# A two-layer decoder trunk: the last two heads of each output projection taken block by block, and the last layer's in two halves of the tokens

## The chip, the cores and the metric

One core of one Trainium2 chip. The metric is the device time of one execution in microseconds (us); lower is better. In the profile PE is TensorE (matmuls), PEld its weight loads, DVE VectorE, ACT ScalarE, POOL GpSimd, and SP SyncE, which issues nearly all DMAs.

## The reference

Input x is 512 tokens by 1024 features, f32. Two pre-norm residual layers run on it and a final norm ends it:

```
for layer in (0, 1):
    u = rmsnorm(h, norm_g[layer])
    h = h + mixer(u)          # layer 0: selected sparse attention; layer 1: dilated attention
out = rmsnorm(h, final_g)     # h * rsqrt(mean(h*h) + eps) * g
mixer: q, k, v, z, ... = u @ w_in ; o = attention(q, k, v) ; return (o * silu(z)) @ w_out
```

Both mixers have 16 heads of width 128 (an inner width of 2048). The output projection is therefore a sum over 16 heads: y[feature block m] = sum over heads t of w_out[t, m]^T o[t], with 8 feature blocks of 128.

## The kernel before

Everything is held turned: features on the 128 partitions, the 512 tokens along the free axis. An f32 operand is split into a rounded part "hi" and a remainder "lo", and each f32 product is three matmuls (hi x hi, hi x lo, lo x hi).

**Weights.** They come in 139 tiles of 128 x 1024, in the order of use. SP loads a tile into one of two raw buffers, ACT rounds it (`w_hi`, L468), POOL subtracts (`w_lo`, L997). There are three slots (`SLOTS`) for split tiles: ACT may overwrite the slot of tile g-3 only when PE has finished with it, which PE tells by the counter `tile_done` (L466). The tiles of layer 0's output projection are `G_OUT[0]` to `G_OUT[0]+15`; the next 64 tiles, from `G_B` on, are layer 1's projections, four for each head (query, key, value, gate), and the last 16 its output projection.

**Order.** Each engine runs its own list in order, written out by hand; engines meet at counting semaphores. An instruction that waits holds back everything behind it on its engine.

**Output projection** (`out_projection`, L350). For each head t, PE goes over the eight PSUM banks in the order `M_ORDER` = 0, 1, 2, 3, 4, 6, 7, 5 with three matmuls of 512 columns per bank. The gated head outputs are split by ACT (`split_o`, L533) and DVE (L828) into two alternating buffers. During head 15, each bank is finished one after the other (`y_done`).

**Between the layers** (`norm(1)` on ACT, L474, and on DVE, L667). For each bank in that order DVE adds it to `h` (L673), ACT makes `u_hi` = h times gain (L471) and the square of h (L483), DVE makes `u_lo` (L683), and POOL sums the squares (L1007). Behind them on ACT stand the splits of tiles `G_B+2` and `G_B+3`, and ahead of them, at the end of `out_projections(0)`, that of tile `G_B+1`. PE starts the query projection of head 0 step by step as `u_lo` comes, then sums the squares over the partitions with a matmul by ones (`sum_squares`, L239), and goes on with the key and value projections; the scale 1/rms is applied after the matmuls. ACT takes the root, DVE inverts it (L968), scales the tables, and makes q and k (`first_rope`, `rope`). Then PE turns v, computes head 0's scores (`scores`, L314) and only then its gate projection.

**Start of layer 1's output projection.** In `head_b(16)` ACT's list is: split of tile `G_OUT[1]+1`, v, `split_o(1, 0)`, `probs_hi`, the gate's silu. DVE's is: v, `split_o(1, 0)`, `probs_lo`. PE's is: turn the probabilities, the last two steps of the gate projection (tile `G_OUT[1]-1`), the last head's `output` (L340), the output projection.

**The end.** Banks are added to h, squared into `last_square`; POOL sums five of the eight squares, PE sums the rest with 128 x 1 matmuls (L250), ACT takes the root of four columns, DVE inverts it and builds four diagonal blocks (L700), PE spreads them over the partitions (`spread`, L258), DVE scales six feature blocks and POOL two (L1109, L1111), and SP stores eight blocks of 128 x 512 in order (L232).

Of the kernel before, what the change touches and what calls it, by code (L numbers as in the profile page):

```python
# [12 lines left out]
P = 128  # L13
# [31 lines left out]
SLOTS = 3  # L45
# [5 lines left out]
BANK[2], BANK[3] = 0, 6  # L51
TURN = [BANK[:n].count(BANK[n]) for n in range(PROJECTIONS)]
# [10 lines left out]
M_ORDER = (0, 1, 2, 3, 4, 6, 7, 5)  # L63
POOL_OUT = (2, 5)
SQUARES = 3
POOL_SQUARES = 5
# [10 lines left out]
def build(nc, xT, x_rows, gains, weights, rope_tables, dilated_bias, causal_bias, ident_in, outT):  # L77
    with ExitStack() as ctx:
# [16 lines left out]
        square = sb("square", [P, SQUARES, SEQ])  # L95
# [37 lines left out]
        last_square = gated[:, 0:KT, :]  # L133
# [3 lines left out]
        o_lo = sb("o_lo", [P, 2, SEQ], F32R)  # L137

# [14 lines left out]
        ones_ready, squares_ready, squares_added = sem("ones_ready"), sem("squares_ready"), sem("squares_added")  # L153
# [10 lines left out]
        bank_read = {b: sem(f"bank_read{b}") for b in (0, 1, 6)}  # L164
# [36 lines left out]
        def _(sp):  # L201
# [25 lines left out]
            for at, m in enumerate(M_ORDER):  # L227
                if at in POOL_OUT:
                    sp.wait_ge(out_pool, POOL_OUT.index(at) + 1)
                else:  # L230
                    sp.wait_ge(out_dve, at + 1 - sum(p < at for p in POOL_OUT))
                sp.dma_start(outT[m * P:(m + 1) * P, :], h[:, m, :]).then_inc(out_stored, 16)  # L232
            sp.wait_ge(out_stored, 16 * KT)

        @block.tensor
        def _(pe):
# [4 lines left out]
            def sum_last_squares():  # L241
                for at in range(POOL_SQUARES, KT + 1):
                    if at < KT:
                        pe.wait_ge(squares_ready, KT + at + 1)
                        of = last_square[:, at, :]
                    else:
                        pe.wait_ge(squares_added, KT - 1 + POOL_SQUARES - 1)
                        of = square_sum[:, :]
                    for i in range(QB):
                        last = pe.matmul(ps[:, 0, i:i + 1], of[:, i * P:(i + 1) * P], ones[:, 0:1],  # L250
                                         start=(at == POOL_SQUARES and i == 0), stop=(at == KT and i == QB - 1))
                last.then_inc(sum_done, 1)
                spread(1, 2 * QB)
# [95 lines left out]

            def out_projection(layer, t):  # L350
                g = G_OUT[layer] + t
                wait_for_tile(pe, g)
                pe.wait_ge(o_lo_ready, layer * HEADS + t + 1)
                for m in M_ORDER:
                    if t == 0 and m < 2:
# [4 lines left out]
                    blk, first, final = slice(m * P, (m + 1) * P), t == 0, t == HEADS - 1  # L360
                    pe.matmul(ps[:, m, :], w_hi[:, g % SLOTS, blk], o_hi[:, t % 2, :], start=first, stop=False)  # L361
                    pe.matmul(ps[:, m, :], w_hi[:, g % SLOTS, blk], o_lo[:, t % 2, :], start=False, stop=False)  # L362
                    last = pe.matmul(ps[:, m, :], w_lo[:, g % SLOTS, blk], o_hi[:, t % 2, :], start=False, stop=final)  # L363
                    if m == M_ORDER[-1]:
                        last.then_inc(tile_done, 1)
                    elif final:
                        last.then_inc(y_done, 1)

# [16 lines left out]

            def head_b(hd):
                new, attend, last_new = hd < HEADS, hd > 0, hd == HEADS - 1
                n, tile = HEADS + hd - 1, G_B + 4 * hd
                if attend and new:
                    scores(n, 0, R_B + 2 * hd - 1)  # L390
                    project(tile - 1)
                if not new:
                    project(tile - 1, range(0, 2))
                    turn_v(tile - 2)
                    project(tile - 1, range(2, 6))
                if new:
# [782 lines left out]
```

## Time and profile before

| | before |
|---|---|
| three timed runs | 993.38 us median (992.07 to 996.82) |
| the profiled execution's own time | 990.09 us |
| its span, first to last instruction | 988.3 us |
| PE busy | 953.0 us, 96% |
| DVE, ACT, POOL busy | 582.1, 437.0, 501.4 us |
| mean granted TensorE clock | 0.987 of full speed |

The busy times are sums over the whole span. With PE busy 96% of it, the time can only change where PE stands still: at the beginning, between the layers (437 to 463 us), and after its last product (970 to 988 us). A new gap anywhere else shows in full.

### The profile page before, as it was taken

The page shows a single profiled execution, that of the slowest core. Times are in us where ns is not written, and L with a number is a line of the kernel's source. Part 1 is how long each engine was busy: PE and PEld are TensorE (multiplying, and loading weights), DVE is VectorE, ACT ScalarE, POOL GpSimd, SP SyncE. Part 2 cuts the span into 40 slices and gives each one's busy share as a digit, 9 for nine tenths or more (in the row PEclk, how much of TensorE's full clock was granted, in tenths as well). Part 3 has the DMA queues.
Part 4 walks back from the last instruction along what each step waited for, and adds up shares of the span by engine and source line. Part 5 has one row for each costly group of instructions (what it writes and reads, how often), then busy time and mean ns, then how long its engine had stood idle before and what let it go on. Part 6 is the DMA issues. An engine that isn't in the chain of part 4 may idle for free.

```text
span 988.3 us, 12365 instructions
## 1 busy us (share of the span) xinstructions
PE 953.0 (96%) x4629; PEld 803.8 (81%) x4629; DVE 582.1 (59%) x1028; ACT 437.0 (44%) x766; POOL 501.4 (51%) x355
## 2 busy tenths in 40 slices
PE   5799999999999999988999999999999999999995
PEld 4698888788888888866888888888888888888884
DVE  6588887756657554567555545445555555455444
ACT  5375323445445533254444454444444444542322
POOL 1665444555555534457445545545455455544433
PEclk9899999999999999999999999999999999999996
DMA  8222222211111213222122122222222221222312
GB/s 315 85 95 76 86 96 97 77 52 43 65 43 43 65 64 107 86 86 86 65 86 86 64 86 74 75 85 65 86 79 71 86 86 64 86 64 86 107 43 86
DMA packets 23964, 81.43 MB, mean 82 GB/s; under 512 B 2784, under 2 KB 3040, under 8 KB 23904
## 3 DMA queue, kind: packets, MB, share of 16 engines
q1 hardware_dynamic: 23616, 80.36, 24.2%
q8 instruction: 37, 0.61, 0.2%
q10 hardware_dynamic: 288, 0.27, 0.1%
q14 instruction: 23, 0.19, 0.1%
HBM read 78.52 MB, written 2.10 MB: 82 GB/s over the span
## 4 chain that ended last, share of the span: by engine, by line
PE 91%; DVE 5%; POOL 1%; ACT 1%; issue 1%; DMA 0%; POOLq 0%; DVEq 0%; ACTq 0%
PE ps L265 19%; PE ps L267 18%; PE ps L266 18%; PE ps L361 6%; PE ps L363 6%; PE ps L362 6%; PE ps L337 4%; PE ps L323 2%; PE ps L324 2%; PE ps L347 2%; PE ps L346 2%; PE ps L322 2%; PE ps L345 2%; DVE u_lo L683 1%; PE ps L304 1%; PE ps L305 1%
## 5 line engine op out<-in xcount | busy, mean ns | idle before, releaser
L997 POOL TENSOR_TENSOR w_lo<-w_raw,w_hi 128x1024 fp32r<-128x1024 f32 x137 | 330.8, 2415 | 344.5 <-ACT w_hi L468 343.6
L265 PE MATMUL ps<-u_hi,w_hi 128*128 128x512 f32 (+1 forms) x856 | 338.7, 396 | 19.9 <-DVE u_lo L683 11.2
L267 PE MATMUL ps<-u_hi,w_lo 128*128 128x512 f32 (+1 forms) x856 | 332.9, 389 | 0.0
L266 PE MATMUL ps<-u_lo,w_hi 128*128 128x512 f32 (+1 forms) x856 | 332.6, 389 | 0.0
L468 ACT ACTIVATE w_hi<-w_raw 128x1024 fp32r<-128x1024 f32 x138 | 146.3, 1060 | 251.6 <-PE ps L267 137.3
L265 PEld LDWEIGHTS ps<-u_hi,w_hi 128*128 128x128 f32 x856 | 162.6, 190 | 52.7 <-issue 11.1
L267 PEld LDWEIGHTS ps<-u_hi,w_lo 128*128 128x128 f32 x856 | 162.3, 190 | 31.7
L266 PEld LDWEIGHTS ps<-u_lo,w_hi 128*128 128x128 f32 x856 | 162.8, 190 | 29.2 <-issue 0.5
L830 DVE TENSOR_TENSOR o_lo<-gated,o_hi 128x512 fp32r<-128x512 f32 x32 | 76.5, 2390 | 84.8 <-ACT o_hi L537 84.8
L740 DVE TENSOR_TENSOR by_sin<-ps,scaled 64x512 f32<-64x512 f32 x96 | 66.1, 688 | 90.3 <-PE ps L267 89.2
L361 PE MATMUL ps<-o_hi,w_hi 128*128 128x512 f32 x256 | 101.0, 394 | 0.0
L363 PE MATMUL ps<-o_hi,w_lo 128*128 128x512 f32 x256 | 100.4, 392 | 0.0
L362 PE MATMUL ps<-o_lo,w_hi 128*128 128x512 f32 x256 | 99.3, 388 | 0.0
L1029 POOL TENSOR_SCALAR probs<-probs,inv_den 128x512 f32<-128x512 f32 (+3 forms) x128 | 66.1, 539 | 48.4 <-DVE inv_den L809 48.4
L814 DVE TENSOR_TENSOR pT_lo<-ps,pT_hi 128x384 fp32r<-128x384 f32 (+1 forms) x96 | 51.6, 590 | 49.7 <-ACT pT_hi L530 49.7
L524 ACT ACTIVATE probs<-neg_s,neg_max 128x512 f32<-128x512 f32 (+3 forms) x128 | 70.6, 554 | 22.6 <-DVE neg_max L802 22.6
L745 DVE TENSOR_TENSOR rotated<-by_cos,by_sin 128x512 f32<-128x512 f32 x48 | 75.5, 1574 | 1.6
L530 ACT ACTIVATE pT_hi<-ps 128x384 fp32r<-128x384 f32 (+1 forms) x96 | 43.3, 524 | 48.5 <-PE ps L337 48.5
L363 PEld LDWEIGHTS ps<-o_hi,w_lo 128*128 128x128 f32 x256 | 48.1, 188 | 11.3
L362 PEld LDWEIGHTS ps<-o_lo,w_hi 128*128 128x128 f32 x256 | 48.1, 188 | 10.7
L361 PEld LDWEIGHTS ps<-o_hi,w_hi 128*128 128x128 f32 x256 | 48.1, 188 | 9.5
L1012 POOL TENSOR_TENSOR q_lo<-rotated,q_hi 128x512 fp32r<-128x512 f32 x32 | 42.1, 1316 | 23.2 <-ACT q_hi L490 23.2
(121 smaller groups left out, 1163.6 us busy)
## 6 DMA issues: line engine op xcount, KB each, us to landing
w_raw<-weights SPq DMA_DIRECT2D x138, 512.0 KB, 3.2
gated<-x_rows SPq DMA_DIRECT2D x4, 512.0 KB, 9.0
outT<-h SPq DMA_DIRECT2D x8, 256.0 KB, 2.2
h<-x_turned SPq DMA_DIRECT2D x7, 256.0 KB, 6.2
table<-rope_tables SPq DMA_DIRECT2D x2, 512.0 KB, 9.5
w_raw<-weights SPq DMA_DIRECT2D x2, 256.0 KB, 4.0
h<-x_turned ACTq DMA_DIRECT2D x1, 256.0 KB, 3.9
bias_b<-dilated_bias SPq DMA_DIRECT2D x1, 256.0 KB, 11.7
```

The source lines that it names most:

```text
L265: pe.matmul(out, w_hi[:, g % SLOTS, blk], u_hi[:, k, tokens], start=(at == 0), stop=False)
L266: pe.matmul(out, w_hi[:, g % SLOTS, blk], u_lo[:, k, tokens], start=False, stop=False)
L267: last = pe.matmul(out, w_lo[:, g % SLOTS, blk], u_hi[:, k, tokens], start=False, stop=(at == KT - 1))
L361: pe.matmul(ps[:, m, :], w_hi[:, g % SLOTS, blk], o_hi[:, t % 2, :], start=first, stop=False)
L362: pe.matmul(ps[:, m, :], w_hi[:, g % SLOTS, blk], o_lo[:, t % 2, :], start=False, stop=False)
L363: last = pe.matmul(ps[:, m, :], w_lo[:, g % SLOTS, blk], o_hi[:, t % 2, :], start=False, stop=final)
L468: act.activation(w_hi[:, g % SLOTS, :], w_raw[:, g % 2, :], ACT.Copy).then_inc(w_hi_ready, 1)
L524: act.activation(probs[:, cols], neg_s[:, cols], ACT.Exp, bias=neg_max[:, i:i + 1], scale=-1.0, accum_out=den[:, i:i + 1]).then_inc(exp_do ...
L740: dve.tensor_tensor(by_sin[out, :], ps[other, BANK[n], :], scaled[other, 1, :], ALU.mult)
L745: dve.tensor_tensor(rotated[:, r % 2, :], by_cos[:, :], by_sin[:, :], ALU.add).then_inc(rotated_ready, 1)
L830: dve.tensor_tensor(o_lo[:, t % 2, :], gated[:, t, :], o_hi[:, t % 2, :].bitcast(F32), ALU.subtract).then_inc(o_lo_ready, 1)
L997: pool.tensor_tensor(w_lo[:, g % SLOTS, :], w_raw[:, g % 2, :], w_hi[:, g % SLOTS, :].bitcast(F32), ALU.subtract).then_inc(w_lo_ready, 1)
```

## The change

1. Both output projections run 14 heads as before, and then heads 14 and 15 together, bank by bank. A third buffer for the split head outputs is laid over `k_hi` and `k_lo`.
2. ACT's `split_o` of head t waits for `tile_done` at `G_OUT + max(t - 2, 0)` where it was `G_OUT + t - 1`.
3. Between the layers all eight squares have their own buffer (in `gated`), and DVE adds them, behind its last `u_lo`, where POOL had added them.
4. PE's order in layer 1's first head: the sum of squares after four steps of the key projection; the gate projection before the first scores, in PSUM bank 7.
5. At the end, layer 1's first 14 heads are added to h in full width; heads 14 and 15 then run for tokens 0 to 255 and again for 256 to 511. The final norm of the first half (squares, sum by POOL, root, diagonals, spread) stands among the products of the second, and its output is scaled and stored first. There are 16 stores of 128 x 256.

```diff
+BANK[N_B + 3] = 7
-POOL_SQUARES = 5
+POOL_SQUARES = 6
+HALVES = (slice(0, SEQ // 2), slice(SEQ // 2, SEQ))
+SUM_BANKS, SPREAD_BANKS = (0, 2), (1, 3)
-        last_square = gated[:, 0:KT, :]
+        square = gated[:, 0:KT, :]
+        o_his = [o_hi[:, 0, :], o_hi[:, 1, :], k_hi[:, :]]
+        o_los = [o_lo[:, 0, :], o_lo[:, 1, :], k_lo[:, :]]
...
 # PE
+            def sum_last_squares(half):
+                added = KT if half == 0 else POOL_SQUARES
+                pe.wait_ge(residual_ready, 3 * KT + SUM_BANKS[half] + 1)
+                for at in range(added, KT + 1):
+                    if at < KT:
+                        pe.wait_ge(squares_ready, (1 + half) * KT + at + 1)
+                        of = square[:, at, :]
+                    else:
+                        pe.wait_ge(last_added, half * (KT - 1) + added - 1)
+                        of = square_sum[:, :]
...
+            def spread_last(half):
+                pe.wait_ge(diagonal_ready, QB + (half + 1) * QB // 2)
...
+            def last_out_projections(layer, tokens, ends):
+                for at, m in enumerate(M_ORDER):
+                    if layer:
+                        pe.wait_ge(residual_ready, (2 if ends else 1) * KT + at + 1)
+                    last = out_block(layer, HEADS - 2, m, tokens, layer == 1, False)
+                    if ends and m == M_ORDER[-1]:
+                        last.then_inc(tile_done, 1)
+                    last = out_block(layer, HEADS - 1, m, tokens, False, True)
+                    if ends and m == M_ORDER[-1]:
+                        last.then_inc(tile_done, 1)
+                    else:
+                        last.then_inc(y_done, 1)
...
+                    if layer and m == M_ORDER[4]:
+                        sum_last_squares(0)
+                    if layer and m == M_ORDER[6]:
+                        spread_last(0)
...
+            def first_head_b():
+                project(G_B, u_after=KT)
+                project(G_B + 1, range(0, 4))
+                sum_squares()
+                project(G_B + 1, range(4, KT))
+                project(G_B + 2)
+                project(G_B + 3)
+                turn_v(G_B + 2)
...
 # ACT
             def split_o(layer, t):
                 act.wait_ge(gated_ready, layer * HEADS + t + 1)
-                act.wait_ge(tile_done, G_OUT[layer] + t - 1)
-                act.activation(o_hi[:, t % 2, :], gated[:, t, :], ACT.Copy).then_inc(o_hi_ready, 1)
+                act.wait_ge(tile_done, G_OUT[layer] + max(t - 2, 0))
+                act.activation(o_his[t % 3], gated[:, t, :], ACT.Copy).then_inc(o_hi_ready, 1)
...
                 for t in range(HEADS):
                     if G_OUT[layer] + t + 2 < TILES:
                         split_w(G_OUT[layer] + t + 2)
-                    if t < HEADS - 1:
-                        split_o(layer, t + 1)
+                    if t < HEADS - 2:
+                        split_o(layer, t + 2)
...
+            def last_norm(half):
+                for at, m in enumerate(M_ORDER):
+                    act.wait_ge(residual_ready, (2 + half) * KT + at + 1)
+                    tokens = HALVES[half]
+                    act.activation(square[:, at, tokens], h[:, m, tokens], ACT.Square).then_inc(squares_ready, 1)
+                    if half and at == 5:
+                        last_root(0)
...
 # DVE, norm(): behind the last u_part
+                for at in range(1, KT):
+                    dve.wait_ge(squares_ready, at + 1)
+                    if at > 1:
+                        dve.wait_ge(squares_added, at - 1)
+                    dve.tensor_tensor(square_sum[:, :], square[:, 0, :] if at == 1 else square_sum[:, :],
+                                      square[:, at, :], ALU.add).then_inc(squares_added, 1)
...
 # DVE, the end (behind the full-width additions of 14 heads)
+            for at in range(KT):
+                last_residual(0, at)
+            for at in range(KT - 1):
+                last_residual(1, at)
+                if at == 5:
+                    last_inverse(0)
+            last_residual(1, KT - 1)
+            for at in range(KT):
+                last_scale(0, at)
+                if at == 4:
+                    last_inverse(1)
...
 # POOL
-            add_squares(1)
             split_w(G_B + 2)
             split_w(G_B + 3)
...
-            add_squares(2)
+            add_squares(0)
+            add_squares(1)
```

## Rows read from the trace of the kernel before

**Rows 1.** The page: busy times of PE, and shares of the chain that ended last.
```profile
PE 953.0 (96%) x4629; PEld 803.8 (81%) x4629; DVE 582.1 (59%) x1028; ACT 437.0 (44%) x766; POOL 501.4 (51%) x355
...
PE 91%; DVE 5%; POOL 1%; ACT 1%; issue 1%; DMA 0%; POOLq 0%; DVEq 0%; ACTq 0%
```

**Rows 2.** Timeline of ACT between the layers: start, duration (us), line, [idle before <- releaser].
```profile
432.11 1.06 ACT L468 ACTIVATE w_hi<-w_raw 128x1024 fp32r<-128x1024 f32 x1 [3.91 <-PE ps L363]
...
434.48 0.72 ACT L471 ACTIVATE u_hi<-h,gain 128x512 fp32r<-128x512 f32 x1
```

**Rows 3.** Timeline of DVE and POOL between the layers; last, DVE's groups by form (mean ns).
```profile
436.75 0.73 DVE L683 SCALAR_TENSOR_TENSOR u_lo<-h,gain,u_hi 128x512 fp32r<-128x512 f32 x1
...
438.00 1.19 DVE L683 SCALAR_TENSOR_TENSOR u_lo<-h,gain,u_hi 128x512 fp32r<-128x512 f32 x1
...
438.79 1.55 POOL L1007 TENSOR_TENSOR square_sum<-square_sum,square 128x512 f32<-128x512 f32 x1
...
439.72 1.17 DVE L683 SCALAR_TENSOR_TENSOR u_lo<-h,gain,u_hi 128x512 fp32r<-128x512 f32 x1
...
458.04 2.40 POOL L997 TENSOR_TENSOR w_lo<-w_raw,w_hi 128x1024 fp32r<-128x1024 f32 x1
459.08 1.90 DVE L745 TENSOR_TENSOR rotated<-by_cos,by_sin 128x512 f32<-128x512 f32 x1
...
L705 DVE TENSOR_TENSOR scaled<-table,rstd 128x512 f32<-128x512 f32 x4 | 2.6, 680 | 0.0
```

**Rows 4.** Timeline of PE between the layers.
```profile
437.34 0.40 PE L265 MATMUL ps<-u_hi,w_hi 128*128 128x512 f32 x1
...
447.74 0.50 PE L265 MATMUL ps<-u_hi,w_hi 128*128 128x512 f32 x1 [0.73 <-DVE u_lo L683]
...
448.88 1.12 PE L239 MATMUL ps<-square_sum,ones 128*128 128x512 f32 x2 [0.18 <-POOL square_sum L1007]
...
463.04 0.50 PE L322 MATMUL ps<-k_hi,q_hi 128*128 128x512 f32 x1 [0.67 <-POOL k_lo L1012]
```

**Rows 5.** Timeline of PE after its long idle time near the start; a window behind it (sixth value PEclk).
```profile
39.95 0.80 PE L265 MATMUL ps<-u_hi,w_hi 128*128 128x512 f32 x1 [5.28 <-DVE by_cos L756]
...
40.00:45.00 5.00, 5.00 (x14) 3.99 (x15) 4.04 (x7) 2.11 (x3) 4.84 (x3) 0.59 0.36 108
```

**Rows 6.** Timeline of ACT and PE at the start of layer 1's output projection.
```profile
875.73 0.62 ACT L537 ACTIVATE o_hi<-gated 128x512 fp32r<-128x512 f32 x1
...
880.04 0.39 PE L267 MATMUL ps<-u_hi,w_lo 128*128 128x512 f32 x1
880.27 0.39 PE L345 MATMUL ps<-pT_hi,v_hi 128*128 128x512 f32 x1
```

**Rows 7.** Timeline of PE: matmuls of 256 columns, and the one behind them.
```profile
881.50 0.28 PE L345 MATMUL ps<-pT_hi,v_hi 128*128 128x256 f32 x1
...
881.86 0.22 PE L345 MATMUL ps<-pT_hi,v_hi 128*128 128x128 f32 x1
```

**Rows 8.** Timeline of the end; last, a DVE group of 256 columns (mean ns).
```profile
965.49 5.50 DVE L673 TENSOR_TENSOR h<-ps,h 128x512 f32<-128x512 f32 x8 [4.76 <-PE ps L363]
...
969.06 4.11 POOL L1007 TENSOR_TENSOR square_sum<-square_sum,gated 128x512 f32<-128x512 f32 x3
...
969.87 0.40 PE L363 MATMUL ps<-o_hi,w_lo 128*128 128x512 f32 x1
...
973.52 1.85 PE L250 MATMUL ps<-ones,square_sum 128*128 128x1 f32 x8
...
976.84 2.08 PE L258 MATMUL ps<-square_sum,ones 128*128 128x512 f32 x2 [1.47 <-DVE square_sum L700]
...
983.77 0.69 POOL L1111 TENSOR_SCALAR h<-h,gain 128x512 f32<-128x512 f32 x1
...
984.49 1.32 SPq L232 DMA_DIRECT2D outT<-h  x3
...
L802 DVE CUSTOM_DVE_ANT_0 neg_s<-ps,bias_b 128x256 f32<-128x256 f32 x16 | 6.7, 421 | 0.0
```

More of the change, by code:

```diff
@@ L226, in _ @@
                 load_tile(g)
[L227 to L233, printed above, removed]
+            for half, tokens in enumerate(HALVES):
+                for at, m in enumerate(M_ORDER):
+                    if half and at in POOL_OUT:
+                        sp.wait_ge(out_pool, POOL_OUT.index(at) + 1)
+                    elif half:
+                        sp.wait_ge(out_dve, KT + at + 1 - sum(p < at for p in POOL_OUT))
+                    else:
+                        sp.wait_ge(out_dve, at + 1)
+                    sp.dma_start(outT[m * P:(m + 1) * P, tokens], h[:, m, tokens]).then_inc(out_stored, 16)
+            sp.wait_ge(out_stored, 16 * 2 * KT)
         @block.tensor
@@ L359, in out_projection @@
                         pe.wait_ge(gated_ready, (layer + 1) * HEADS)
[L360 to L364, printed above, removed]
+                    end = layer == 1 and t == HEADS - 3
+                    last = out_block(layer, t, m, ALL, t == 0, end)
+                    if end and m != M_ORDER[-1]:
+                        last.then_inc(y_done, 1)
[6 more added lines that the diff above has]
+                    if ends and m == M_ORDER[-1]:
                         last.then_inc(tile_done, 1)
-                    elif final:
+                    last = out_block(layer, HEADS - 1, m, tokens, False, True)
+                    if ends and m == M_ORDER[-1]:
+                        last.then_inc(tile_done, 1)
+                    else:
                         last.then_inc(y_done, 1)
+                    if not ends:
+                        continue
+                    if layer and m == M_ORDER[4]:
+                        sum_last_squares(0)
+                    if layer and m == M_ORDER[6]:
+                        spread_last(0)
             def head_a(hd):
@@ L648, in _ @@
             head_a(HEADS + 2)
+            split_o(0, 1)
             out_projections(0)
             act.preload_act_table(ACT.Sqrt)
-            norm(1)
+            norm()
             split_w(G_B + 2)
@@ L696, in inverse_of_rows, with diagonal @@
                 dve.reciprocal(inv_turned[:, :], root_turned[:, :]).then_inc(inv_turned_ready, 1)
-            def diagonal():
-                for i in range(QB):
+            def diagonal(blocks):
+                for i in blocks:
                     dve.tensor_scalar(square_sum[:, i * P:(i + 1) * P], ident[:, :], inv_turned[:, i:i + 1], None,
@@ L906, in _ @@
             dve.wait_ge(inv_turned_ready, 1)
-            diagonal()
+            diagonal(range(QB))
             dve.wait_ge(spread_done, 1)
@@ L964, in _ @@
                 split_o(0, t)
-            norm(1)
+            norm()
             first_rope()
```

202 lines of the change are left out of this document (121 added, 81 removed).

## The prediction

> **What bounds the kernel now.** I read the page first: PE is busy 953.0 of 988.3 us and holds 91% of the chain that ended last [rows 1]. So an edit pays only where PE stands still, and costs wherever it opens a gap. Then, engine by engine, the timelines of the three places that the change touches. Between the layers PE starts layer 1's query projection at 437.34, but its last step waits for u_lo until 447.74, the sum of squares runs at 448.88 and head 0's scores wait for k_lo until 463.04 [rows 4]. At the end the last product starts at 969.87, POOL's last product runs to 984.46 (983.77 + 0.69), and the span ends at 988.3 with the stores [rows 8]. The third place is the start of layer 1's output projection, where PE goes from the gate projection straight to the last head's output (880.04, 880.27) [rows 6].
>
> **Part 1, u between the layers: +1.7 us.** The pair of heads takes the same 48 products of 512 columns, 0.23 apart (880.04, 880.27 [rows 6]); it starts 11.0 us before 437.34, at 426.3, and finishes its first bank after six of them, at 427.7, where head 15 alone finished it at 432.5 (three after 431.8). So DVE can add early. ACT can't follow. Its list has the split of tile G_B+1 ahead of the norm; that needs the slot of head 14's tile. Before, head 14 ended a whole head before the end: the split ran at 432.11, after waiting 3.91 us for PE, and the first u_hi at 434.48 [rows 2]. Bank by bank, head 14 gives up its tile with its last bank, three products before the end of the pair: 4.8 us later (21 x 0.23). So the split starts at 436.9 and the first u_hi at 439.3. Behind the waiting split are the table load, all u_hi and all squares; DVE waits for them before its second u_lo, PE before its first step.
> From there the chain is quicker, since POOL has no squares to add. A u_lo beside POOL's addition takes 1.17 us, an undisturbed one 0.73 [rows 3]: POOL's 1.55 us from 438.79 ends at 440.34 and DVE's from 439.72 at 440.89, the undisturbed time less 0.18 behind it. POOL and DVE exclude each other on operations with two SBUF inputs. A bank's round (addition to h, u_lo) falls from 1.72 (438.00 to 439.72) to 1.25 us (436.75 to 438.00, before POOL's operations took hold). The first u_lo has to let POOL end the split of G_B+1 (436.9 + 1.1 + 2.4 = 440.4) and ends at 441.0; six rounds and the last u_lo follow, and ACT's last u_hi just ahead of it: 449.4. PE's last step of the query projection moves from 447.74 to 449.45.
>
> **Part 2, the squares on DVE: +3.5 us, and +1.8 us of clock.** The seven additions start at 449.4, each with two SBUF inputs: 0.68 us alone (the group of L705 [rows 3]), 0.72 with the wait for the one before. But ACT, after its last square, splits G_B+2 at 449.1 and G_B+3 at 450.5, and POOL's two subtractions of 2.4 us fall among them. The row of such a collision: L745 at 459.08 took 1.90 us behind a POOL operation of 2.40 begun at 458.04 [rows 3]. Two additions fit before POOL starts, one between its two operations, four behind: 7 x 0.72 + 2 x 2.3 less some overlap = 9.2 us, to 458.6. Bounds: 5.0 us if nothing collides, 9.8 if all is serial; I take 9.2, by that row.
> PE is in order and meets the sum after the query projection (450.25) and twelve products of the key projection (2.7 us): it stands from 453.0 to 458.6, 5.6 us. Its cover, the rest of the key projection, is queued behind the wait. The work ahead of the scores from there is the sum 1.0, the other twelve products 2.7, value and gate projections 10.9 (48 x 0.227), turning v 0.5: 473.7 at full clock. Before, the scores started at 463.04 and the gate projection (5.4 us) came behind, so the like point is 468.5: +5.2 in all, of which 1.7 is part 1. The remaining 3.5 is the stall less what the reordering gives back: the old wait for k_lo (some 2 us from 460.8) is now covered, since k is ready 1 us before PE asks (from the end of the sum to k_lo it took 13.1 us, 449.9 to 463.0 [rows 4], so from 459.6 to about 472.7).
> The clock: after 5.28 us without work PE restarted at 39.95 with products 0.43 us apart, and the window 40 to 45 shows a granted clock of 0.59, that is some four us at 1.2 GHz and the rest at 2.4 [rows 5]. A stall of 5.6 us is as long. Four us at half speed lose 2 us; bounds 0 and 2.2 us; I take 1.8, since the sum itself, f32, is part of it (2.08 us at the low clock [rows 8] against 1.12 [rows 4]). Parts 1 and 2 together: +7.0.
>
> **Part 3, split_o(1, 0): +2.3 us.** For t = 0 the new wait is for one more tile: layer 1's last gate projection. Before, ACT made this o_hi at 875.73, while PE was busy with that projection [rows 6]. Now it waits for PE's product of 880.04 (ends 880.43), which PE issues only after turning the probabilities. Queued behind it on ACT is the rounding of these probabilities, on DVE the o_lo and their remainders, and PE's `output` needs them. From 880.5: o_hi 0.62, o_lo 0.68, first remainder 0.69, with hand-overs 882.5, where PE started at 880.27. Bounds 1.5 (engines overlap fully) and 2.8. In layer 0 the new wait comes behind the rounding of the probabilities, and PE has the last head's `output` (1.9 us, 880.27 to 882.1 in layer 1 [rows 6, 7]) to do before it needs this o_lo, 1.4 us away: nothing.
>
> **Part 4, the end: -2.3 us.** Halves: 96 products of 256 columns. Three of them took 0.36 us (881.50 to 881.86), 0.12 each [rows 7]: 11.5 us against 48 x 0.23 = 11.0, +0.5. They start where the pair would, 969.87 + 0.23 - 11.0 = 959.1; a bank of a half is 0.72. DVE is free for 4.76 us before its additions [rows 8], which hides the eight full-width ones.
> The first half's sum needs seven POOL additions. At 512 columns one takes 1.37 (4.11 / 3) [rows 8]; at 256, with a fixed part, I take 0.8 (bounds 0.69 and 1.37): 5.6 us from about 964.1 to 969.7, while PE is there at 968.5: a wait of 1.2 (968.5 is 13 banks on). The four small f32 passes: 0.6 to 0.9 (1.85 / 8 each [rows 8]). ACT takes this root only behind the square of the second half's sixth bank, so behind that bank (971.1) come its addition and square (1.0 with hand-overs) and root, inverse and two diagonals (the 1.47 us that PE waited before the spread [rows 8], less two diagonals, 1.0 to 1.1): 973.2, where PE is ready at 971.8: a wait of 1.4; the spread of half width 0.5. The last product ends at 970.1 + 0.5 + 1.2 + 0.7 + 1.4 + 0.5 = 974.4.
> Behind it: last addition and square 1.0 (a half-width DVE operation is 0.42 [rows 8]), the rest of the sum 1.3, root, inverse and diagonals 1.0, spread 1.1 at the low clock (half of 2.08), then a scaled block, the copy and POOL's two blocks, 5.5 us at full width (978.92 to 984.46) and about 3.4 at half: 982.2. Before, 984.46. Three stores are issued behind it in 1.32 us [rows 8], as before, and the half-size last one lands no later than a full one. So -2.3. Bounds: +1 (POOL's half addition as long as a full one, which lengthens the first wait) and -5 (neither wait happens).
> Of the halves' price the Trainium skill says otherwise ("TensorE: Matmul & The Clock Gate", Back-to-back issue gap): N/2.4 + 2.5 ns at full clock, an estimate of 109 ns for 256 columns and 216 for 512, by which the halves would add only 0.1 us. This trace disagrees: it shows 120 and 230, and the sum goes by them.
>
> **Sum.** 7.0 + 2.3 - 2.3 = +7.0 us on 990.09, the profiled execution's own time (span and 1.8 around it): 997.1. The timed runs' median is 3.3 above that execution; a difference carries over, 993.38 + 7.0 = 1000.4.
>
> **Rivals.**
> *The stall in the middle is small.* If additions and POOL's splits don't meet, or share, the additions end at 454.4, PE waits 1.4 and the clock stays; part 2 becomes -0.7. Sum: 1.7 - 0.7 + 2.3 - 2.3 = +1.0, 994.4. For it: the order depends on some 0.1 us at 450.2. Against: the last square exists only at 449.2, the additions would need 5 us from there, and nothing but PE's own tiles keeps ACT from splitting at 449.1 and 450.5.
> *The faster one: PE goes straight through from 437.34.* Place: ACT's queue at the end of layer 0's projection. If the first u_hi starts before about 432, all u_lo are ready by PE's pace, the sum starts at 445.5 and k_lo is there 14.1 us later, at 459.6, with PE's other work done by 457.0; the like point falls from 468.5 to 459.6: -8.9, with parts 3 and 4 cancelling 984.5. It decides when ACT isn't held by tile G_B+1. For it: that is the only thing in ACT's list in the way. Against: the wait of 3.91 us on PE that the same instruction already shows [rows 2].
> *The end gives nothing.* If PE's clock falls in its two waits, the second half's products run at half speed (0.21 us more each for a 256-column pair) and the waits lengthen: the end costs +1 to +2, sum about +11, 1004. Against: neither wait is a third as long as the idle time of rows 5.
>
> **How the numbers follow.** Forecast 1000.4, chance 0.63; its own range, from the bounds of parts 2 to 4, is 997 to 1003.5, and about 0.06 of it lies within 0.5% (up to 998.35). Small stall 0.2, straight through 0.09, nothing at the end 0.08. Within 0.5% (5 us, about what a measurement of this kernel can tell from no change): 0.2 + 0.06 = 0.26. Faster: 0.09. Slower: 0.57 + 0.08 = 0.65. The range reaches down into the small stall and up to the last rival: 994.5 to 1004.
>
> **What would show it.** Right: ACT's split of G_B+1 at about 436.9 with the first u_hi 2.4 us behind; seven DVE additions of which two last about 2.5 us; PE idle over 5 us in the key projection with products 0.43 us apart after it; PE idle some 2 us before head 31's output; waits of PE near the fifth and seventh bank of the second half; a last product near 974.4 + 9.3. Wrong: u_hi beside the pair of heads, a sum of squares before 455, or a clock of 1.0 after the stall.

## The result, and the profile after

| | before | after |
|---|---|---|
| timed runs, median | 992.73 us (991.42 to 996.82, 4 runs) | 1003.88 us (1002.98 to 1006.2, 4 runs) |
| ratio to before | | 1.0109, 95% interval 1.0074 to 1.0144 |
| the profiled execution, and its span | 990.09, 988.3 us | 1003.15, 1001.3 us |
| mean granted TensorE clock | 0.987 | 0.980 |

The 993.38 us from which the forecast was made is the median of three of these four runs of the kernel before. Slower by 1.1%, some 11 us; predicted were 7.0, and the time lies just inside the upper end of the range (1004.0). PE is busy 956.8 us [rows 1: 953.0], but the span grew by 13.0: most of it is PE standing still. The page of the changed kernel, busy times and chain:

```profile
PE 956.8 (96%) x4663; PEld 807.8 (81%) x4663; DVE 590.6 (59%) x1060; ACT 437.9 (44%) x775; POOL 491.8 (49%) x356
...
PE 90%; DVE 4%; ACT 2%; POOL 1%; DMA 1%; issue 1%; SPq 1%; DVEq 0%; POOLq 0%; ACTq 0%
```

To find where, I cut each profile at the same four products of PE, read from its timeline: A, the first product behind the long wait for `by_cos` near the start; C, the last product of layer 0's output projections; E, the first product of layer 1's; and the end of the span. The same cuts serve for every experiment below.

| us, one profile each | A | A to C | C to E | E to end | span |
|---|---|---|---|---|---|
| before | 39.95 | 397.16 | 445.03 | 106.16 | 988.3 |
| before, second profile | 43.02 | 396.99 | 445.05 | 105.14 | 990.2 |
| before, wait at the start (b3) | 39.59 | 397.19 | 448.23 | 105.99 | 991.0 |
| **after** | 42.88 | 397.73 | 454.33 | 106.36 | 1001.3 |
| e1 ScalarE not held | 42.98 | 397.95 | 447.24 | 106.43 | 994.6 |
| e2 GpSimd waits | 44.20 | 397.86 | 448.75 | 105.89 | 996.7 |
| e3 `split_o` a tile sooner | 42.30 | 398.69 | 452.72 | 106.39 | 1000.1 |
| e4 own buffer | 42.32 | 397.39 | 454.44 | 105.95 | 1000.1 |
| e5 wait at the start | 40.32 | 399.04 | 454.76 | 106.38 | 1000.5 |
| e6 PE sums more | 42.39 | 399.11 | 456.52 | 103.78 | 1001.8 |
| e7 all edits | 40.72 | 397.67 | 438.41 | 101.20 | 978.0 |
| e8 e7, old end | 40.69 | 397.75 | 438.45 | 105.11 | 982.0 |
| e9 e7, two queues | 40.01 | 397.57 | 438.45 | 100.37 | 976.4 |

Of the 13.0 us, 2.9 lie ahead of A, where nothing was changed (e5, b2 and b3 below). The other 10.1 are +0.57 (A to C), +9.30 (C to E) and +0.20 (E to the end). A difference of a microsecond or two in one cell need not be the edit's: e3, e5 and e6 are 1 to 1.4 us longer from A to C at the same code, e6 with a granted clock of 0.50 from 44 to 48 us where the changed kernel shows 0.76. From C to E e6 is 2.2 us longer at the same code (0.50 from 464 to 468 where the changed kernel shows 0.78), and the kernel before differs by 1.0 us from E to the end in its own two profiles. So verdicts rest on the median and on the rows of the stretch together.

Between the layers, ACT first, as in [rows 2]: start, duration, and in brackets the idle time and its releaser.

```profile
440.41 1.06 ACT L535 ACTIVATE w_hi<-w_raw 128x1024 fp32r<-128x1024 f32 x1 [9.31 <-PE ps L377]
441.48 1.28 ACT L727 ACT_TABLE_LOAD   x1
442.78 0.72 ACT L538 ACTIVATE u_hi<-h,gain 128x512 fp32r<-128x512 f32 x1
```

ACT stood 9.31 us for tile G_B+1's slot, and everything else is queued behind that split. Then DVE and POOL, as in [rows 3]:

```profile
452.80 0.69 DVE L761 TENSOR_TENSOR square_sum<-gated 128x512 f32<-128x512 f32 x1
453.59 8.64 DVE L761 TENSOR_TENSOR square_sum<-square_sum,gated 128x512 f32<-128x512 f32 x6
...
453.64 5.65 POOL L1118 TENSOR_TENSOR w_lo<-w_raw,w_hi 128x1024 fp32r<-128x1024 f32 x2 [9.76 <-ACT w_hi L535]
```

Six additions, 0.69 us for the first alone, take 8.64, because POOL's two splits lie among them. PE, as in [rows 4], waits for both:

```profile
440.61 0.39 PE L377 MATMUL ps<-o_hi,w_lo 128*128 128x512 f32 x1
444.58 0.47 PE L285 MATMUL ps<-u_hi,w_hi 128*128 128x512 f32 x1 [3.58 <-DVE u_lo L792]
...
462.29 2.07 PE L249 MATMUL ps<-square_sum,ones 128*128 128x512 f32 x2 [5.66 <-DVE square_sum L761]
...
478.87 0.47 PE L342 MATMUL ps<-k_hi,q_hi 128*128 128x512 f32 x1
```

The clock falls after both waits, to 1.2 GHz. The first fall costs nothing: the last step of the query projection starts at 452.94, at u_lo's pace, as forecast (449.45 and the profile's shift of 3.5). Windows of the same stretch; PEclk is the value behind POOL's:

```profile
444.00:448.00 4.00, 3.27 (x8) 2.17 (x9) 4.00 (x7) 3.97 (x8) 0.00 (x0) 0.66 0.40 131
...
460.00:464.00 4.00, 1.71 (x3) 0.83 (x3) 3.73 (x6) 0.00 (x0) 0.00 (x0) 0.50 0.44 131
464.00:468.00 4.00, 4.00 (x15) 3.15 (x14) 3.94 (x3) 1.97 (x2) 0.00 (x0) 0.78 0.00 0
```

Ahead of layer 1's output projection, as in [rows 6]: ACT's o_hi now waits for PE's last gate product, and PE for what is queued behind it.

```profile
890.97 0.63 ACT L613 ACTIVATE o_hi<-gated 128x512 fp32r<-128x512 f32 x1 [4.70 <-PE ps L287]
...
890.48 0.40 PE L287 MATMUL ps<-u_hi,w_lo 128*128 128x512 f32 x1
892.98 0.49 PE L365 MATMUL ps<-pT_hi,v_hi 128*128 128x512 f32 x1 [2.11 <-DVE pT_lo L923]
```

The end, as in [rows 8]: PE's two waits inside the second half, the last product, the last spread and POOL's last product.

```profile
983.34 0.58 PE L264 MATMUL ps<-ones,square_sum 128*128 128x1 f32 x4 [1.81 <-POOL square_sum L1128]
986.82 1.22 PE L272 MATMUL ps<-square_sum,ones 128*128 128x256 f32 x2 [0.80 <-DVE square_sum L809]
988.91 0.41 PE L377 MATMUL ps<-o_hi,w_lo 128*128 128x256 f32 x1
...
993.23 1.22 PE L272 MATMUL ps<-square_sum,ones 128*128 128x256 f32 x2 [1.07 <-DVE square_sum L809]
...
997.54 0.48 POOL L1235 TENSOR_SCALAR h<-h,gain 128x256 f32<-128x256 f32 x1
```

Behind the first of these waits the clock falls, so the rest of the products and the whole last norm run at 1.2 GHz:

```profile
982.00:984.00 2.00, 0.66 (x6) 0.69 (x7) 0.00 (x0) 0.42 (x1) 1.73 (x3) 1.00 0.00 0
984.00:986.00 2.00, 2.00 (x12) 1.73 (x11) 0.59 (x2) 0.57 (x2) 1.70 (x3) 0.65 0.00 0
986.00:988.00 2.00, 1.21 (x4) 1.00 (x4) 1.06 (x4) 0.42 (x1) 1.21 (x2) 0.50 0.00 0
```

### The profile page after: what moved, and what is told of

It reads as the page before. It is cut to its first block, busy times and chain, and to the rows that moved or that the text cites. A ratio compares the mean times of both kernels' runs of the same rounds, so it can differ in the third digit from the quotient of the medians.

```text
span 1001.3 us, 12494 instructions
## 1 busy us (share of the span) xinstructions
PE 956.8 (96%) x4663; PEld 807.8 (81%) x4663; DVE 590.6 (59%) x1060; ACT 437.9 (44%) x775; POOL 491.8 (49%) x356
## 4 chain that ended last, share of the span: by engine, by line
PE 90%; DVE 4%; ACT 2%; POOL 1%; DMA 1%; issue 1%; SPq 1%; DVEq 0%; POOLq 0%; ACTq 0%
PE ps L285 18%; PE ps L287 18%; PE ps L286 18%; PE ps L377 6%; PE ps L375 6%; PE ps L376 6%; PE ps L357 4%; PE ps L343 2%; PE ps L344 2%; PE ps L367 2%; PE ps L342 2%; PE ps L366 2%; PE ps L365 2%; DMA gated<-x_rows 1%; PE ps L324 1%; DVE square_sum L761 1%
## 5 line engine op out<-in xcount | busy, mean ns | idle before, releaser
L939 DVE TENSOR_TENSOR o_lo<-gated,o_hi 128x512 fp32r<-128x512 f32 x22 | 47.3, 2150 | 58.6 <-ACT o_hi L613 58.6
L377 PE MATMUL ps<-o_hi,w_lo 128*128 128x512 f32 (+1 forms) x184 | 70.8, 385 | 0.0
L375 PE MATMUL ps<-o_hi,w_hi 128*128 128x512 f32 (+1 forms) x184 | 70.2, 382 | 0.3 <-DVE z_f L826 0.3
L376 PE MATMUL ps<-o_lo,w_hi 128*128 128x512 f32 (+1 forms) x184 | 70.5, 383 | 0.0
L826 DVE TENSOR_TENSOR z_f<-ps,rstd 128x512 f32<-128x512 f32 x32 | 22.0, 688 | 50.0 <-PE ps L287 50.0
L342 PE MATMUL ps<-k_hi,q_hi 128*128 128x512 f32 (+3 forms) x128 | 42.3, 330 | 2.2 <-POOL q_lo L1134 1.2
L566 ACT ACTIVATE q_hi<-rotated 128x512 fp32r<-128x512 f32 x32 | 20.3, 633 | 54.2 <-DVE rotated L854 51.4
```

What stands on the lines that cost most here:

```text
L375: pe.matmul(out, w_hi[:, g % SLOTS, blk], hi[:, tokens], start=first, stop=False)
L376: pe.matmul(out, w_hi[:, g % SLOTS, blk], lo[:, tokens], start=False, stop=False)
L377: return pe.matmul(out, w_lo[:, g % SLOTS, blk], hi[:, tokens], start=False, stop=final)
```

## The experiments

The first four were run together with the kernel before (992.27 us). e4, whose median is within 0.4 us of the changed kernel's, also serves as its stand-in there. "Below the changed kernel" compares medians of different batches; where the ratios to before say something else, it is said.

**e1: ScalarE splits tile G_B+1 late, so that it isn't held.** Rival: the additions bound the stretch.

```
 def norm():                                  # ScalarE
     for at, m in enumerate(M_ORDER):
+        if at == KT - 1:
+            split_w(G_B + 1)
 def out_projections(layer):
-    for t in range(HEADS):
+    for t in range(HEADS if layer else HEADS - 1):
```

> The changed kernel, with one move: ScalarE splits tile G_B+1 of the weights of layer 1's first head in the norm, ahead of its last bank's products, and no longer at the end of layer 0's projections. My theory (ScalarE stands for the split while the last head's products run, so the mask, its squares and the small halves of the output come late): the first big half of the output between the layers is written 7 to 9 us sooner after the last projection product than the 2.2 us of the changed kernel, never mind the sign: the table load and the first half no longer wait for the weights' tile, TensorE's 3.6 us of standing shrinks to under 1 us, and layer 1's scores come about 4 us sooner, up to 7 if the pause at the sum shrinks too: 997 to 1000 us against 1003.9. The rival (the additions on VectorE and GpSimd bound the stretch and ScalarE's hold lies beside them) expects at most 1.5 us: 1002.4 or more, with TensorE still waiting over 5 us for the sum of squares.

Measured: 996.38 us, ratio to before 1.0042 (1.0029 to 1.0054); 7.5 below the changed kernel. C to E fell by 7.1. The first u_hi is ready before the projection's end, PE goes on at full clock, and the additions begin 7 us sooner, at 445.85. But they collide as before: 9.6 us, and PE's wait for the sum stays. ACT, DVE and the list of PE's waits in e1:

```profile
430.36 1.06 ACT L535 ACTIVATE w_hi<-w_raw 128x1024 fp32r<-128x1024 f32 x1 [3.91 <-PE ps L377]
431.43 1.28 ACT L729 ACT_TABLE_LOAD   x1
432.73 0.73 ACT L538 ACTIVATE u_hi<-h,gain 128x512 fp32r<-128x512 f32 x1
```

```profile
445.85 2.88 DVE L763 TENSOR_TENSOR square_sum<-gated 128x512 f32<-128x512 f32 x1
448.83 6.62 DVE L763 TENSOR_TENSOR square_sum<-square_sum,gated 128x512 f32<-128x512 f32 x6
```

```profile
PE ps L249 <- DVE square_sum L763: 5.8, 1, 5.8
```

The rival falls on the size of the gain, though PE does still wait over 5 us for the sum, as it expected. Two forecasts were too small: the first u_hi (the expectation's "first big half") stands 8.2 us ahead of the projection's last product, 10.4 sooner than in the changed kernel and not 7 to 9, and the time is 0.6 below the range. e1 also shows that the hold and the collision are two separate costs.

**e2: GpSimd's two splits wait for the additions.** Rival: the chain of additions alone is long enough.

```
     out_projections(0)                       # GpSimd
+    pool.wait_ge(squares_added, KT - 1)
     split_w(G_B + 2)
     split_w(G_B + 3)
```

> The changed kernel, with one wait more: GpSimd splits tiles G_B+2 and G_B+3 of the weights only after VectorE has added the squares of the banks. My theory (VectorE's additions are held up by GpSimd's two splits, 8.6 us for the last six of them and the small halves): they take about 5 us, TensorE's wait for the sum falls from 5.7 us to about 1.5, its clock stays up more, and the time falls by 4.4 to 6 us, to 998 to 999.5. The rival (the chain of dependent additions alone is what TensorE waits for, or the splits put off then come late for the products that read them) expects 1 us or less, or a loss: 1003 or more, with the 5.7 us gone to a wait for the weights' small halves.

Measured: 998.51 us, ratio 1.006 (1.0048 to 1.0073); 5.4 below. As the theory has it: six additions in 4.67 us, a wait of 1.7, and no fall of the clock behind it (1.00 from 460 to 464, where the changed kernel has 0.50). DVE, the waits and the window in e2:

```profile
455.03 4.67 DVE L761 TENSOR_TENSOR square_sum<-square_sum,gated 128x512 f32<-128x512 f32 x6
```

```profile
PE ps L249 <- DVE square_sum L761: 1.7, 1, 1.7
```

```profile
460.00:464.00 4.00, 4.00 (x17) 2.95 (x17) 3.94 (x5) 1.97 (x2) 4.00 (x2) 1.00 0.20 51
```

**e3: `split_o` for t = 0 as before.**

```
-    act.wait_ge(tile_done, G_OUT[layer] + max(t - 2, 0))
+    act.wait_ge(tile_done, G_OUT[layer] + max(t - 2, 0) - (t == 0))
```

> The changed kernel, with the split of the attention's output for the first half of the tokens waiting for one tile of products fewer, as in the kernel before. My theory (the one tile more leaves TensorE with nothing to run while ScalarE and VectorE make the operands of the next projection's first products): the 2.1 us wait at the head of layer 1's output projection goes, and the 0.3 us at layer 0's too: 2.3 to 2.8 us less, 1001.1 to 1001.6. The rival (the operands' splits are late in any case, and the wait only changes its name) expects the same time as the changed kernel, 1003.4 or more, with a wait of 2 us at the same products.

(The edit concerns head 0's output, all of its tokens, and not a first half of the tokens.)

Measured: 1001.57 us, ratio 1.0086 (1.0072 to 1.01); 2.3 below, as the theory says. From the last gate product to E it takes 2.10 us, where the changed kernel takes 4.46; C to E as a whole fell by 1.61 only, since the granted clock between the layers was lower in this profile (0.54 from 464 to 468 for 0.78). The o_hi is made at 887.30, while PE is still in the gate projection, whose last product is followed at once by the last head's output. PE in e3:

```profile
891.61 0.39 PE L287 MATMUL ps<-u_hi,w_lo 128*128 128x512 f32 x1
891.84 0.39 PE L365 MATMUL ps<-pT_hi,v_hi 128*128 128x512 f32 x1
```

The changed kernel's 0.3 us wait for `z_f` ahead of layer 0's projection is gone as well.

**e4: the third buffer in memory of its own.** In the changed kernel's timeline, eight banks of a head whose operands lie in the keys' memory, first and last, then two neighbouring banks of the next head:

```profile
413.18 0.40 PE L375 MATMUL ps<-k_hi,w_hi 128*128 128x512 f32 x1
...
418.09 0.40 PE L375 MATMUL ps<-k_hi,w_hi 128*128 128x512 f32 x1
...
418.79 0.39 PE L375 MATMUL ps<-o_hi,w_hi 128*128 128x512 f32 x1
419.48 0.39 PE L375 MATMUL ps<-o_hi,w_hi 128*128 128x512 f32 x1
```

A bank of three products is 0.70 us apart there ((418.09 - 413.18) / 7) and 0.69 elsewhere.

```
-    o_hi = sb("o_hi", [P, 2, SEQ], F32R)
+    o_hi = sb("o_hi", [P, 3, SEQ], F32R)
     ...
-    o_his = [o_hi[:, 0, :], o_hi[:, 1, :], k_hi[:, :]]
+    o_his = [o_hi[:, 0, :], o_hi[:, 1, :], o_hi[:, 2, :]]
```

> The changed kernel, with the third buffer of the attention's output in memory of its own and not in that of the keys' halves. The trace of the changed kernel shows the output projections' products 0.233 us apart where their operands lie in the keys' memory and 0.229 elsewhere, 0.5 us a layer. Theory (where the operands lie makes the difference): every head's products 5.49 us a head, about 1 us in all, 1002.9. Rival (another cause, such as the writes of three buffers beside the products): the 0.233 stays with the same heads, 1003.9.

Measured: 1004.21 us, ratio 1.0119 (1.0102 to 1.0135): no gain in the median, which can't tell 1 us. The profiles can: layer 0's output projection, first to last product, takes 87.74 us against 88.26, and the other profiles agree, 88.24 to 88.27 in all six with the buffer in the keys' memory, 87.72 to 87.74 in all seven without. In layer 1 the full-width heads take 76.97 for 77.41. The 48 products of 256 columns that follow go the other way, 5.54 us for 5.43. The place costs 0.5 us in layer 0 and 0.4 in layer 1; why, no run shows.

**e5, b2 and b3: the start.** A is late, at 42.3 to 44.2 us, in the changed kernel's profile and in those of e1 to e4 and e6. Near 36 us DVE's first rotated index head and POOL's split of a weights tile are due at the same time. In the changed kernel DVE comes 0.01 us later and takes 2.74 us for an operation that takes 0.56 in the kernel before's first profile, where both start at 36.05 and POOL's split takes 2.77 for 2.34. DVE and POOL there:

```profile
36.80 2.74 DVE L876 TENSOR_TENSOR rotated<-by_cos,by_sin 128x384 f32<-128x384 f32 x1
...
36.79 2.34 POOL L1118 TENSOR_TENSOR w_lo<-w_raw,w_hi 128x1024 fp32r<-128x1024 f32 x1
```

e5 is the changed kernel, b3 the kernel before, each with this line; b2 is the kernel before as it is:

```
+    pool.wait_ge(rotated_ready, R_IQ + 1)    # GpSimd
     split_w(4, moved=R_IQ)
```

> The changed kernel, with one wait more at its start, far from the change: GpSimd begins the split of the fourth weights tile after VectorE's first rotated index head. In all five profiles of the changed kind GpSimd's split begins 0.01 us before that rotation, which then takes 2.74 us where the kernel before shows 0.56, and the projections after the spread begin at 42.3 to 44.2 us against 39.95. Theory (a coin's fall between the two engines, dear if GpSimd is first): the rotation takes 0.56, these projections begin 2.2 us sooner, the median falls by up to 2.2 us to 1001.7, and all runs lie closer together. Rival (GpSimd's split, begun later, is then what TensorE or VectorE waits for): no gain, 1003.9 or more.

> The kernel before, unchanged, for a second profile of its start. If which of the two engines comes first there is chance, it may show either the 0.56 us rotation with projections from 39.95 us or the 2.74 us one with projections 2 us later; if it belongs to the change, it shows 0.56 again.

> The kernel before with the wait at the start alone (GpSimd's split of the fourth weights tile behind the first rotated index head). If the fall of that coin costs both kernels alike: 0.5 to 2.2 us less than before, 989.6 to 991.3, the projections after the spread from 40 to 41 us. That is then the kernel before with which the one of all edits (979.7, ratio 0.9875) has to be compared for the worth of the block by block order. Rival (the kernel before falls on the good side nearly always): no difference.

e5: 1001.81 us, ratio 1.0101 (1.0086 to 1.0116), 2.1 below the changed kernel by the medians, 0.8 by the ratios, whose intervals overlap; so the profile has to show it, and it does: the rotation takes 0.56 again and A is at 40.32. But its times lie no closer together (1000.83 to 1004.47): other chance remains. b2 tells whether the change causes the loss. The kernel before, in its second profile, shows the same one:

```profile
36.94 2.74 DVE L767 TENSOR_TENSOR rotated<-by_cos,by_sin 128x384 f32<-128x384 f32 x1
...
36.93 2.34 POOL L997 TENSOR_TENSOR w_lo<-w_raw,w_hi 128x1024 fp32r<-128x1024 f32 x1
```

So the kernel before has the loss too, and there it is chance. Whether the changed kernel ever escapes it isn't shown: all six profiles of it without the new wait have it. b3: 990.38 us, ratio 0.9986 (0.9977 to 0.9995): the coin costs the kernel before 1.4 us on the average of the ratio. b3's profile shows a second coin: C to E is 3.2 us longer at the same code. PE waits some 0.7 us before each of the last steps of the query projection, as in [rows 4], and this time the clock fell there. The window 444 to 448 in b3, then in the first profile of before:

```profile
444.00:448.00 4.00, 3.89 (x8) 2.16 (x8) 3.35 (x3) 2.34 (x4) 3.71 (x3) 0.50 0.00 0
```

```profile
444.00:448.00 4.00, 2.18 (x7) 1.23 (x8) 3.69 (x4) 2.67 (x4) 3.71 (x3) 1.00 0.00 0
```

The fall itself makes the sum of squares only 0.3 us later, counted from C. Most of the 3.2 us comes behind it: DVE reaches `rotated` later and meets POOL's split of a weights tile, 2.49 us for the 0.85 of the first profile of before, and PE waits 2.29 for v_f where it waited 0.78. Then the clock falls again (0.63 from 464 to 468). DVE and PE in b3:

```profile
451.22 2.49 DVE L728 TENSOR_TENSOR rotated<-by_cos,by_sin 128x512 f32<-128x512 f32 x1
...
463.60 1.11 PE L311 MATMUL ps<-ident,v_f 128*128 128x128 f32 x4 [2.29 <-DVE v_f L710]
```

**e6: at the end TensorE sums three of the first half's squares itself.**

```
-POOL_SQUARES = 6
+FIRST_SQUARES, POOL_SQUARES = 5, 6
     ...
-    added = KT if half == 0 else POOL_SQUARES
+    added = POOL_SQUARES if half else FIRST_SQUARES
```

> The changed kernel, with another sharing of the first half's sum at the end: GpSimd adds the squares of five banks, and TensorE sums those of the last three itself with six small products more. Theory: the 1.8 us in which TensorE waits for GpSimd's additions go, but the root still stands behind ScalarE's square of the second half's sixth bank, so TensorE waits up to 1.5 us longer for the diagonal; with less standing the clock keeps up longer: 0.5 to 3 us less in all, 1001 to 1003.4. Rival (the standing only changes its place, and the last chain is the same): 1003.4 or more, with TensorE's waits behind 981 us summing to the same 3.7 us.

Measured: 1002.03 us, ratio 1.0094 (1.0076 to 1.0111); 1.9 below by the medians, 1.5 by the ratios, whose intervals overlap, so the profile decides: E to the end is 2.6 shorter, where the profiles that share the changed kernel's end (e1 to e5) lie within 0.5 of it. The wait for POOL is gone, the one for the diagonals grew from 0.80 to 1.34, and the clock stays at 1.00 until 994. The rival falls: of the 3.7 us of waits, 2.4 are left (1.34 and 1.07). PE and the windows of e6:

```profile
985.90 0.58 PE L264 MATMUL ps<-ones,square_sum 128*128 128x1 f32 x4
989.36 0.70 PE L272 MATMUL ps<-square_sum,ones 128*128 128x256 f32 x2 [1.34 <-DVE square_sum L809]
```

```profile
984.00:988.00 4.00, 4.00 (x36) 3.81 (x34) 1.27 (x3) 1.37 (x4) 2.74 (x4) 1.00 0.00 0
988.00:992.00 4.00, 2.04 (x16) 1.88 (x15) 2.40 (x8) 1.21 (x4) 0.72 (x1) 1.00 0.00 0
```

**e7: all edits together.** e1 to e6, and:

```
-    project(G_B + 1, range(0, 4))            # TensorE, between the layers
-    sum_squares()
-    project(G_B + 1, range(4, KT))
+    project(G_B + 1)
+    sum_squares()
     ...
-    if half and at == 5:                     # ScalarE, at the end
+    if half and at == 4:
         last_root(0)
     ...
-    if layer and m == M_ORDER[6]:            # TensorE, at the end
+    if layer and m == M_ORDER[7]:
         spread_last(0)
```

> The changed kernel with the edits of all six experiments, the products of tile G_B+1 all ahead of the sum of squares, and at the end the first root behind ScalarE's square of the fifth bank (not the sixth) and its spread behind the last bank's products. If the parts add up where they lie in different stretches: between the layers 10 to 12 us less (the two stalls there can't both be won twice), 2.4 at the head of layer 1's output projection, 1 by the buffer, 2 at the start, 1 to 4 at the end: 984 to 988 us, that is 4 to 8 below the kernel before. Rival (the block by block order costs more than its stalls, so that the kernel before is the floor, and stalls come back elsewhere): 992 or more.

Measured: 979.74 us, ratio to before 0.9875 (0.9861 to 0.9888), better than the forecast: C to E is 15.9 us shorter than in the changed kernel (10 to 12 and 2.4 were expected there), E to the end 5.2 (1.5 to 4.5 expected). "Can't both be won twice" was too careful: besides Part 3's 2.36 the stretch gave back 13.6, a little more than e1's 7.1 and e2's 5.6 together. The three edits shown above were not run by themselves, so what they are worth isn't known. Against the kernel before with the wait at the start (b3, ratio 0.9986), e7's 0.9875 is 1.1% less, some 11 us; whether the late split of tile G_B+1 or the other mendings would help the kernel before's own order, no run tells. The sum of squares no longer waits, and the clock is at 1.00 from 436 to 472 and again through the last products. PE in e7 between the layers:

```profile
449.73 1.02 PE L249 MATMUL ps<-square_sum,ones 128*128 128x512 f32 x2
451.37 0.47 PE L285 MATMUL ps<-u_hi,w_hi 128*128 128x512 f32 x1 [0.61 <-POOL w_lo L1119]
```

**e8: e7 with the end of the kernel before.**

```
-    for t in range(HEADS - 2):               # TensorE
-        out_projection(1, t)
-    ...
-    for half, tokens in enumerate(HALVES):
-        last_out_projections(1, tokens, half == 1)
+    for t in range(HEADS):
+        out_projection(1, t)
+    sum_last_squares()
     ...                                      # final norm and stores over whole banks
```

> The kernel of all edits, with the end of the kernel before: layer 1's heads all in turn, whole banks, one final norm behind the last product, eight stores. It isolates what the end by halves is worth once its waits are mended. From the profiles: from layer 1's first output product to the end of the span the kernel of all edits takes 101.2 us, the kernel before 105.1 and 106.2 in its two profiles: the mended end is worth 4 to 5 us, so this kernel takes 984 to 985, ratio to before 0.992 to 0.993. Rival (part of that is the clock, which stays up because of the middle, not the end): less than 2 us, 0.9895 or lower.

Measured: 984.93 us, ratio 0.9922 (0.9909 to 0.9935). E to the end is 105.11 against e7's 101.20: the mended end is worth 3.9 us in the profiles, 4.7 in the ratios. The rival falls: C to E and the clock behind it are the same in both (438.45 and 438.41; 1.00 from 468 to 950).

**e9: e7 with three of the last stores on ScalarE's queue.**

```
+ACT_OUT = (2, 7, 5)
     ...                                      # SyncE leaves these out
+    for at in ACT_OUT:                       # ScalarE, behind last_root(1)
+        ...
+        act.dma_start(outT[m * P:(m + 1) * P, HALVES[1]], h[:, m, HALVES[1]]).then_inc(out_stored, 16)
```

> The kernel of all edits, with three of the last sixteen stores issued by ScalarE. In its profile SyncE issues the sixteen one behind the other, 8.2 us from 968.0 to 976.2, while the last data is ready at 974.7. Theory (SyncE's issue is what ends last): the last store is issued near 975.2 and the time falls by about 1 us, 978.7, ratio to before 0.9865, which the median may not tell from none: the profile's end will. Rival (the landing of the last data or VectorE's and GpSimd's scaling is the bound): the end of the span behind the last product stays at the 11.2 us of the kernel of all edits.

Measured: 978.69 us, ratio 0.9866 (0.9852 to 0.9879). SyncE's queue in e7, then ScalarE's and SyncE's in e9 (start, length of the row of issues), and POOL's last product in e9:

```profile
968.01 8.21 SPq L242 DMA_DIRECT2D outT<-h  x16
```

```profile
972.68 1.60 ACTq L750 DMA_DIRECT2D outT<-h  x3
...
967.24 6.33 SPq L243 DMA_DIRECT2D outT<-h  x13
...
973.44 0.48 POOL L1246 TENSOR_SCALAR h<-h,gain 128x256 f32<-128x256 f32 x1
```

Sixteen issues one behind the other take 0.51 us each. Counted from E, SyncE's row of thirteen ends 1.9 us sooner, the last issue of all, now ScalarE's, 1.2, and the span 0.8. The last issue ends at 974.28, 0.36 us behind the last data (973.92), where in e7 it ended 1.5 behind: now the data, not the queue, is late. The medians alone would not tell e9 from e7.

## Why the prediction was right or wrong

**Parts 1 and 2 (+7.0): right in size and in every time.** C to E grew by 9.30, less Part 3's 2.36: 6.94. With the profile's shift of 3.5 us (PE leaves the pair at 440.84 instead of 437.34), the forecasts read: split of G_B+1 at 440.4 (440.41), first u_hi at 442.8 (442.78), additions from 452.9 (452.80) to 462.1 (462.23), PE's wait 5.6 (5.66), scores with the clock's 1.8 at 479.0 (478.87). The fall of the clock was there, 0.50 and then 0.78.
What the account hid is what each part is worth. It charged 1.7 us to ScalarE's hold, measured against the kernel before, whose last step of the query projection is itself held back by u_lo; taking the hold away alone returned 7.1 us (e1), and taking the collision away alone 5.6 (e2). Their sum is more than the 6.94 lost, because the new order has a gain of its own: with everything mended (e7), C to E is 6.6 us below the kernel before. That is the faster rival, "PE goes straight through", priced at -8.9. It named one condition, ScalarE free of tile G_B+1. e1 fulfils it and comes out at 996.4, not 984.5; its C to E, less Part 3, is 0.15 below the kernel before. The second condition, additions that don't meet GpSimd's splits, was missing from it.

**Part 3 (+2.3): right**, 2.36 in the profile, 2.3 by e3. "In layer 0: nothing" was nearly right: a wait of 0.3.

**Part 4 (-2.3): wrong by 2.5 us.** E to the end came out at +0.20 against the first profile of before (+1.22 against the second). From E the last product was to start at 92.1 us (974.3 less 882.14); it started at 93.97: 0.4 of the 1.8 is the buffer's place, the rest the first wait (1.81 for 1.2; POOL's additions 0.86 each, for 0.8) and the products behind it at half speed, less a shorter second wait (0.80 for 1.4). Behind the last product another 1.2 us went, to the sums and the spread at the low clock, and the stores gave 0.5 back. The step that failed is the sentence with which I set the clock aside, "neither wait is a third as long as the idle time of rows 5". The clock fell behind the first wait, 1.8 us. The last rival had this mechanism, priced at +1 to +2 on the end. e6 shows it by taking that one wait away: the clock held and 2.6 us came back. e8 against e7 shows that the halves themselves are a gain, 3.9 us.

**Not in the sum at all:** the third buffer's place, 0.5 us in layer 0 and 0.4 in layer 1 (e4). And the forecast was built on one execution, with A at 39.95, the good side of a coin that the second profile of before lost: A at 43.02, of which the rotation's wait is 2.2. The sum's own range ended at 1003.5; the measured 1003.88 lies inside the stated range only because this was stretched to the last rival, so that the number fell inside is in part luck. The 10.1 us that remain in the profiles without the start agree with the 11.2 of the medians inside its interval (7 to 14 us).

## What to carry to other kernels

When a change opens two stalls in a row, mending either one alone can leave it a loss (996.4 and 998.5, with the kernel before at 992.3), though each mending gives its full worth: mend them together before judging the change (1003.9 became 979.7 with all edits). When work is packed tighter, ask which buffer is now given up last and what stands in the queue behind the instruction that waits for it, and keep dependent VectorE operations away from GpSimd's long ones. And take a second profile of the kernel before: two coins in this one showed 2.2 and 3.2 us in a profile.

## What the runs showed of the hardware that I had not expected

- The granted clock fell to 1.2 GHz shortly after a wait of 1.8 us (0.65, then 0.50 at 984 to 988), and at the same place after one of 1.67 in e4, but not after one of 1.68 between the layers in e2 or of 1.34 in e6: the wait's length alone does not decide. In b3 it fell (0.50) amid a row of 0.7 us waits that left it at 1.00 in the other two profiles of the same code. What of this is the work around the waits and what is chance stays open.
- Two operations with two SBUF inputs, due within 0.01 us of each other, exclude each other in the order in which they come: 0.56 or 2.74 us for DVE's, and 2.77 or 2.34 for POOL's. By the Trainium skill ("SBUF — State Buffer", section "SBUF: two separate sides") the one that starts first holds the shared port pair for its whole instruction and the other blocks; the traces agree.
- Products of 512 columns whose operands lie in the keys' memory stand 0.234 us apart ((418.09 - 413.18) / 21), others 0.229; the first half's 48 products of 256 columns took 5.43 us where head 14's operands lie there and 5.54 without.
- From the first to the last of e7's first 48 products of 256 columns it took 5.54 us, 0.118 each, where 0.12 was used; a store of half width costs SyncE's queue 0.51 us (8.21 / 16, or 6.33 / 13 = 0.49 in e9), no less than a whole one (1.32 / 3 = 0.44 in [rows 8]).
